# Four sliding-mean poolings moved to VectorE under the first projection, and one filling piece moved to the inverses

## What was changed

`FILL2` gets two pieces behind `placed` instead of one, and 16 pieces over the 15 units of the second attention instead of 17 (unit 7 loses its second piece); the number ahead of every step from `level` 0 to `unit` 7 rises by one. GpSimd no longer runs poolings or clears the front of `pool_pad`. VectorE clears it, and in the first projection, whose loop is written out for VectorE, runs pooling 0, 1, 2 and 3 behind the copies of tiles 4, 6, 8 and 10. In `fill1` VectorE no longer pools. At the end of the recurrence VectorE's `serve("out", 1)` moves from behind the scaling to in front of the wait for the root.

```diff
-                            ("placed", 1, 1, 1), ("level", 8, 1, 1), ("solve", 1, 1, 1),
+                            ("placed", 1, 2, 1), ("level", 8, 1, 1), ("solve", 1, 1, 1),
                             ("chunk", 8, 3, 2), ("out", 4, 3, 1), ("turn", 4, 2, 1),
-                            ("unit", 15, 17, 15)])
+                            ("unit", 15, 16, 15)])
...
-            pool.memset(pool_pad[:, :, 0:16], 0.0).then_inc(pad_zero, 1)
...
             serve = lows("fill1", FILL1, FILLED1)
-            serve("norm", 2)
-            pooling(pool, 0)
-            serve("norm", 4)
-            pooling(pool, 1)
             serve("norm", 5)
...
+            dve.memset(pool_pad[:, :, 0:16], 0.0).then_inc(pad_zero, 1)
+            dve.wait_ge(pad_zero, 1)
             dve.wait_ge(inv_done, 1)
-            for i, j in units(dve, INFO["in1"][0], 2):
+            for i, j in units(dve, INFO["in1"][0], 6):
+                t = 2 * i + j
                 dve.wait_ge(chunk_done, chunk("in1", i, j).count(1))
-                at_ = BT if isinstance(i, int) and i == 0 else ACC
-                scaled(p1[:, lin(j, 2, i), :], bank(at_ + j)).then_inc(copied["in1"], 1)
-                if isinstance(i, int) and i == 1 and j == 0:
+                scaled(p1[:, t, :], bank((BT if i == 0 else ACC) + j)).then_inc(copied["in1"], 1)
+                if t == 2:
                     angles()
+                elif t in (4, 6, 8, 10):
+                    dve.wait_ge(copied["in1"], t // 2 - 1)
+                    pooling(dve, t // 2 - 2)
...
-            dve.wait_ge(pooled, sum(POOL_STEPS[:2]))
-            pooling(dve, 2)
-            serve("compress", 0)
-            pooling(dve, 3)
-            for n in (1, 2):
+            for n in (0, 1, 2):
                 serve("compress", n)
...
             dve.tensor_reduce(o_red[:, :], o_sq.rearrange("p c h d -> p (c h) d"), AXX, ALU.add).then_inc(f_dve, 1)
+            serve("out", 1)
             dve.wait_ge(f_act, 4)
...
                 .then_inc(f_dve, 1)
-            serve("out", 1)
```

## The program it belongs to

```python
# block 1
h = rms_norm(x, mix_norm_g); proj = h @ w_in
u, q, kv, nsa_g, merge_g = split(proj)
# pooling: u has 4 groups of 128 channels, windows w = 2, 4, 8, 16
mean   = (cumsum(u)[t] - cumsum(u)[t - w]) / min(t + 1, w)
y_pool = concat((mean - u)[group] @ pool_w[group]) * pool_scale @ w_pool_out
y_nsa  = sparse_attention(q, kv, ...) @ w_nsa_out
x = x + (sigmoid(gate_pool) * y_pool + sigmoid(gate_nsa) * y_nsa) @ w_out
x = x + ffn(x)
# block 2
qa, ka, va, za, ba, aa, qb, kb, vb, ga, gb = split(rmsnorm(x) @ w_in_2)
oa = gated_delta_rule(l2norm(qa), l2norm(ka), va, g, beta)   # chunks of 64: inverse of a triangular matrix, then a recurrence
oa = rmsnorm(oa, gdn_norm_w) * silu(za)
ob = chunk_band_attention(qb, kb, vb, rel_bias)
x = x + (sigmoid(ga) * (oa @ w_branch_a) + sigmoid(gb) * (ob @ w_branch_b)) @ w_out_2
x = x + ffn_2(x); return rmsnorm(x, norm_final_w)
```

## Where the time went without the edit

| | us |
|---|---|
| median of 3 runs | 1564.01 (1562.08 to 1564.02) |
| the profiled execution | 1561.8 |
| its span, first to last instruction | 1560.0 |
| TensorE busy | 1530.2 |
| VectorE busy | 905.6 |
| ScalarE busy | 576.7 |
| GpSimd busy | 211.4 |

### Profiler output for the unedited kernel

How to read it: one execution, slowest core, us unless ns; L and a number is a source line. 1 busy time by engine, 2 the same in 40 slices (tenths; PEclk the granted TensorE clock), 3 DMA queues, 4 the chain that set the end, 5 groups by cost and what they waited for, 6 DMA issues and landing times.

```text
span 1560.0 us, 21485 instructions
## 1 busy us (share of the span) xinstructions
PE 1530.2 (98%) x7704; PEld 1233.1 (79%) x7704; DVE 905.6 (58%) x1446; ACT 576.7 (37%) x885; POOL 211.4 (14%) x263
## 2 busy tenths in 40 slices
PE   9999999999999999999999999999999999999997
PEld 7876676788888888888788888777888888888885
DVE  6138666465666666333775753346566888887333
ACT  5234466444333333222326523236444233222221
POOL 2557212100000000000002462141100000000000
PEclk9999999999999999999999999999999999999998
DMA  6623112242322323222222351252432233223221
GB/s 209 224 75 101 62 42 89 109 146 86 106 94 94 105 85 126 93 93 78 94 95 102 112 149 41 96 209 82 147 123 95 94 96 101 99 94 120 93 93 72
DMA packets 58244, 164.72 MB, mean 106 GB/s; under 512 B 11952, under 2 KB 12344, under 8 KB 58048
## 3 DMA queue, kind: packets, MB, share of 16 engines
q1 hardware_dynamic: 52928, 158.07, 30.5%
q10 hardware_dynamic: 5248, 5.74, 1.2%
HBM read 148.83 MB, written 14.96 MB: 105 GB/s over the span
## 4 chain that ended last, share of the span: by engine, by line
PE 91%; DVE 3%; ACT 2%; DMA 2%; issue 1%; SPq 0%; POOL 0%; DVEq 0%; ACTq 0%
PE banks L1724 27%; PE banks L1725 26%; PE banks L1726 26%; PE banks L1823 2%; PE banks L1834 2%; PE banks L1865 2%; DMA X<-in_x 1%; ACT w_hi L803 1%; PE banks L2144 0%; PE banks L2108 0%; PE banks L2135 0%; PE banks L2124 0%; PE banks L2097 0%; PE banks L2064 0%; DMA w_raw<-in_w_mix 0%
## 5 line engine op out<-in xcount | busy, mean ns | idle before, releaser
L1724 PE MATMUL banks<-h_hi,w_hi 128*128 128x512 f32 x1312 | 525.9, 401 | 6.0 <-DVE stage L1188 2.0
L1726 PE MATMUL banks<-h_hi,w_lo 128*128 128x512 f32 x1312 | 512.1, 390 | 0.0
L1725 PE MATMUL banks<-h_lo,w_hi 128*128 128x512 f32 x1312 | 512.0, 390 | 0.0
L803 ACT ACTIVATE w_hi<-w_raw 128x1024 fp32r<-128x1024 f32 (+1 forms) x226 | 249.3, 1103 | 464.0 <-PE banks L1726 409.0
L1724 PEld LDWEIGHTS banks<-h_hi,w_hi 128*128 128x128 f32 x1312 | 246.6, 188 | 85.7 <-issue 23.6
L1726 PEld LDWEIGHTS banks<-h_hi,w_lo 128*128 128x128 f32 x1312 | 246.7, 188 | 52.3
L1725 PEld LDWEIGHTS banks<-h_lo,w_hi 128*128 128x128 f32 x1312 | 246.9, 188 | 51.0 <-issue 2.9
L562 DVE TENSOR_TENSOR w_lo<-w_raw,w_hi 128x1024 fp32r<-128x1024 f32 (+1 forms) x168 | 217.9, 1297 | 82.2 <-ACT w_hi L803 82.0
L570 POOL TENSOR_TENSOR w_lo<-w_raw,w_hi 128x256 fp32r<-128x256 f32 x232 | 182.4, 818 | 350.4 <-ACT w_hi L803 350.3
L1724 PE MATMUL banks<-act_hi,w_hi 128*128 128x512 f32 x352 | 136.9, 389 | 0.0
L1725 PE MATMUL banks<-act_lo,w_hi 128*128 128x512 f32 x352 | 136.9, 389 | 0.0
(11 more groups left out here) (299 smaller groups left out, 1742.0 us busy)
## 6 DMA issues: line engine op xcount, KB each, us to landing
w_raw<-in_w_up SPq DMA_DIRECT2D x88, 512.0 KB, 3.4
w_raw<-in_w_fill SPq DMA_DIRECT2D x44, 512.0 KB, 3.5
w_raw<-in_w_down SPq DMA_DIRECT2D x32, 704.0 KB, 4.0
late_scratch<-stage SPq DMA_DIRECT2D x44, 256.0 KB, 2.0
w_raw<-in_w_mix SPq DMA_DIRECT2D x16, 512.0 KB, 4.3
sg<-late_scratch SPq DMA_DIRECT2D x16, 512.0 KB, 3.8
w_raw<-in_w_out SPq DMA_DIRECT2D x16, 512.0 KB, 3.5
w_raw<-in_w_in SPq DMA_DIRECT2D x13, 512.0 KB, 3.5
```

The lines of the kernel that those rows point to most:

```text
L803: act.activation(w_hi[:, c.slot, 0:kt * P], w_raw[:, c.slot, 0:kt * P], ACT.Copy)\
L1724: pe.matmul(dst, w_h, hi[:, kr, :], start=first and n == 0, stop=False)
L1725: pe.matmul(dst, w_h, lo[:, kr, :], start=False, stop=False)
L1726: mm = pe.matmul(dst, w_l, hi[:, kr, :], start=False, stop=last and n == len(ks) - 1)
```

## On the chip

About level: a run takes 0.26% more time than it did.

| | before | after |
|---|---|---|
| median of 20 runs, us | 1563.29 (1560.55 to 1566.54) | 1567.33 (1564.59 to 1570.19) |
| the profiled execution's span | 1560.0 | 1565.3 |
| granted clock, mean of the runs (below) | 0.9959 | 0.9949 |

The ratio is 1.0026 (1.0020 to 1.0032): the change makes the kernel 4.0 us slower. The case held likeliest, +2.8 and so within 0.2%, did not come: the cost is above 3.1 us, which had a chance of 0.39. Every run lists its mean granted clock to three digits; the means stand in the table, for before over the 68 runs beside the first eight experiments. In the code after, L1724, L1823, L1991 and L2108 of before are L1721, L1820, L1988 and L2105.

The account below looks back on a forecast made before the run. TensorE, busy 1530.2 of 1560.0 us, was taken as the bound, so only gaps could move. Costs of 1.7 and 1.5 less a gain of 0.4 gave +2.8 on 1564.0: 1566.8 us, range 1563.6 to 1569.4.

Parts of the forecast that it names:

- The case held likeliest: Whole kernel: +2.8 us, 1566.8 us, within 0.2% of before; the forecast itself was given 0.66.
- Part 1: Poolings leave `fill1`: the third pooling product starts earlier, gain 0.4 us, bounds 0 to 1.0.
- Part 2: Poolings enter `in1`: they stretch GpSimd's `w_lo` pieces and delay TensorE, cost 1.7 us, bounds 0.2 to 3.5.
- four new waits of 0.3 to 0.5: Sign in `in1`: TensorE waits on `w_lo` L570 four times between 40 and 80 us.
- One group of 4.31: Time of four `w_lo` pieces against poolings in the profile before, used for three groups in `in1`; 4.0 for the first.
- The rival with GpSimd as the bound: In `in1` every piece of four chunks takes 1.19 us: +4.6, 1568.6 us; chance 0.12.
- Part 3: One more piece behind the inverses: the 1.12 us wait goes, TensorE leaves 0.24 later; unit 7's lost piece costs nothing.
- Part 4: End of the recurrence: the 1.97 us wait goes but three others come, cost 1.5 us, 1.0 to 2.0, including 0.24.
- three waits: End of the recurrence: TensorE waits 0.8 at the first transposes, then some 2.4 each at pieces 84 and 88.
- The sum: Whole kernel: 1.7 + 1.5 - 0.4 = +2.8 us.
- "same": Whole kernel: time within 0.2% (3.1 us) of before; chance 0.54.
- The time: Median of the whole kernel: 1564.0 + 2.8 = 1566.8 us.

Follow-up runs that it names:

- the first eight experiments: Eight follow-up kernels, variants of the kernel before or of the changed kernel, with medians between 1558.80 and 1566.03 us.
- the poolings from PSUM: Kernel before with only the poolings moved to VectorE, one SBUF operand of every pooling step replaced by a PSUM bank: 1562.60 us, 0.9998.
- the filling alone: Kernel before with only the two changed lines of `FILL2`, poolings and copies as before: 1566.03 us, 1.0021.
- the idle products: Two unread products in the `yp_lo` wait: 1558.18 us on the change with poolings held back, earlier serving and square first; 1562.00 on the kernel before.
- the copy alone: Kernel before with only VectorE's `serve("out", 1)` moved in front of the wait for the root: 1562.79 us, 0.9996.
- served early: Changed kernel with ScalarE and VectorE serving the last two `out` steps one step earlier: 1560.28 us, 0.9988.
- the first four experiments: Four follow-up kernels, three with one piece of the change on the kernel before, one with unread matmuls in the changed kernel: 1562.79 to 1566.03 us.

## Review

### Why the prediction was right, and where it was wrong

- **Part 1** right: 0.4 forecast. TensorE's lateness against before is 1.24 at the last filling matmul ahead of L1984 (150.74 to 149.50) and 0.80 at L1988 (153.47 to 152.67), a gain of 0.44.
- **Part 2** right in sum, wrong in its spread: 1.7 forecast, 1.55 read. The first two poolings cost 0.07 and 0.09 instead of 0.35 and 0.43, the last two 0.56 and 0.83 instead of 0.43 each; that these errors cancel is luck. Of four new waits of 0.3 to 0.5 two came, 0.25 and 0.43. One group of 4.31, beside three additions, was taken for all; it should have been scaled by the additions. That the stretch comes from the SBUF operands is shown by the poolings from PSUM. The rival with GpSimd as the bound gave 1568.6, close to the median, but not by its mechanism: it decides from 2.0 us of new waits there.
- **Part 3** right: no gap at L2105, where TensorE is 0.94 late (927.29 to 926.35). Its lateness ahead of the inverses' two pieces is 0.87, so the step cost 0.1 rather than 0.24 in this profile.
- **Part 4** is where it failed, in size: "cost 1.5 us", 1.0 to 2.0. Its three waits are right to 0.1 us where the clock did not fall: the filling alone has 0.74, 2.36 and 2.41, and costs 1.21 for the 1.26 without part 3's share. But the step counted a wait of TensorE as idle time and nothing more. In the profile after, the stretch from L2105 to the second attention goes from 0.94 late to 6.15 (its first product at 1047.54 and 1041.39); less that 0.94 and the 1.36 of the piece done ahead it is 3.85. The waits' 1.26 and the clock's 2 x 1.66, less the 0.36 that the slow matmuls take off the second wait (2.05 for 2.41), make 4.2, within 0.4 of it. Over the runs the clock costs 1.6 on average, about one such stretch in each.
- **The sum** by measured terms: -0.4 + 1.55 + 0.1 + 1.2, and 1.6 for the clock, make 4.0, which is what was measured. So close a match is luck: of the 1.55 TensorE still carries 1.24 at L1984, and the clock's 1.6 is known to some 0.4. Runs at the same mean clock bear out the split: at 0.996 the change's 6 runs average 1565.39 us and before's 30 1562.94, 2.5 apart; at 0.995 it is 5 and 14 runs, 1567.27 and 1564.13, 3.1 apart. That leaves 0.9 to 1.5 of the 4.0 to the clock. The likeliest case, "same", failed by the clock: +2.8 stood 0.3 us from the bound, and nothing was set aside for what a wait does to the work behind it.
- **The time**, 1566.8 forecast and 1567.33 measured, looks better than the cost, 2.8 and 4.0. The forecast started from a median of 3 runs, 1564.01, that stood 0.7 us above the median of 20; that made up for part of the missing cost, by luck.
- The forecast that moving `serve("out", 1)` does nothing, since the count already serves tile 18 earlier, fits the filling alone: its first transposes wait the same 0.74. A variant of the change without that move was not tried.

### What to carry to other kernels

When work is pulled forward in one queue, follow the count through every queue that serves it: the piece, its copy, its `w_hi` and its `w_lo` must all move, or the wait changes its name only. Price a long new wait of TensorE above its length, with a range that takes in a fall of the clock behind it (1.66 us here), and read the clock of all runs, not of one profile. Work on VectorE with SBUF operands, two above all, is free beside GpSimd only where GpSimd has slack; put it behind GpSimd's pieces, or read one operand from PSUM.

### What was not expected of the hardware

The same wait in the same code is followed by a slow stretch in some executions and not in others. Behind the wait for `yp_lo` (2.20 or 2.40 us) the clock fell to 0.50 in six of the ten profiles without the idle products, not in before, after, the copy alone and served early; behind the waits of 2.05 to 2.41 at the end of the recurrence in both of the change's, in neither of the filling's. It did not fall behind that of 1.96 or 1.97 for `stage` in any of five profiles. What decides it stays open. It sets much of the scatter: of the 33 runs of before beside the first four experiments, the 12 at 0.997 average 1561.2 us, the 10 at 0.995 1564.2.
